# Expert blocks of 120 slots instead of 128 in a mixture-of-experts loop on one core

## The chip, the cores and the metric

The kernel runs on one core of a Trainium2 chip, as one program. The metric is the device time of an execution in microseconds. The core has TensorE (PE, with its weight loads shown apart as PEld), VectorE (DVE), ScalarE (ACT), GpSimd (POOL) and SyncE (SP), and 16 DMA engines that serve all queues.

## The reference

Two transformer-like blocks run over 512 tokens of width 1024. The first block (two layers of token mixers and a convolutional feed-forward part) and the state-space mixer of the second block are untouched by the change. What matters is the mixture of experts at the end of the second block:

```python
logits = xt @ router_w + router_b                # 512 tokens, 32 experts
top_val, top_idx = lax.top_k(logits, 4)
gates = softmax(top_val)
...                                              # tokens sorted by expert, cut into blocks of 128 slots
hb = x_pad[toks] @ w1[e] + b1[e]                 # 1024 -> 2048, even columns gate, odd columns value
g_part = minimum(hb[..., ::2], 7.0)
u_part = clip(hb[..., 1::2], -7.0, 7.0)
act = g_part * sigmoid(1.702 * g_part) * (u_part + 1)
y = (act @ w2[e] + b2[e]) * slot_gate            # 1024 -> 1024
out = zeros.at[slot_tok].add(y)                  # back to the tokens
```

Empty slots point to a padding row and have gate 0, so how many slots a block has changes nothing in the result.

## The kernel before

All of the program lies in `build`; the five engines each have a function in which their instructions stand in order, and semaphores tie them together. The first 2257 us compute everything up to the router. Then comes the loop over expert blocks, one block of 128 slots in each turn; the number of blocks is found on the chip. Every expert has at least one block, and one more for each further 128 tokens (`n_blk`, L2457 to L2463, with the count compared to 128, 256 and 384).

**A turn.** A block needs 24 weight tiles of 128 x 1024 f32 (512 KB each): 8 for the first half of `w1`, 8 for the second, 8 for `w2`. SP loads them into a ring of 8 (`load`, L419 to L427), each as soon as the tile 8 places before it has been split (`s_lo`). A weight tile is split into a high part in fp32r and a remainder: ScalarE rounds it into `w_hi` (`round_tile`, L1668 to L1673), VectorE subtracts to `w_lo` (`rest_of_tile`, L2511 to L2515). There are six pairs of `w_hi` and `w_lo` (`SPLITS`), so the split can be six tiles ahead of TensorE. The tokens' rows are split in the same way (`xg_hi`, `xg_lo`). TensorE then makes three products for each tile, in two halves of 512 columns, six matmuls in all (`product`, L1144 to L1152):

```python
for p, (l, r) in enumerate(((left_hi, hi), (left_hi, lo), (left_lo, hi))):
    for n in range(2):
        ins = nc.tensor.matmul(out[n][:], l[:, k, :], r[:, n * 512:(n + 1) * 512], start=False,
                               stop=(k, p) == (KD - 1, 2))
```

The stationary operand is `l[:, k, :]`: 128 rows of the contraction by 128 slots. The moving operand is the weight tile, 512 columns at a time. The slots are therefore the columns of the stationary operand and the partitions of the result. The bias is one more matmul with a selecting operand `sel` (L1140). After the first 8 tiles VectorE and ScalarE make the first half of the SwiGLU (`swiglu`, L2537 to L2551, and `sigmoid`, L1693) while TensorE works on the next 8; four transposes (`act_turned`, L1154 to L1160) bring it into the layout of a stationary operand, and the split gives `act_hi` (L1702) and `act_lo` (L2557). The second half goes the same way beside the `w2` tiles. The orders of VectorE and ScalarE are written out by hand: tiles up to number 12 are split before the first SwiGLU half, and so on; an instruction that waits holds up all behind it on its engine.

**Routing of the next block.** TensorE finds the tokens and gates of the next block by four small matmuls with the one-hot `pick` (`meta_of_slots`, L1090). GpSimd (`route`, L536 to L567) turns them into row numbers, gathers 128 rows of 4 KB from `x_rows` by an indirect DMA (L495), builds the `pick` of the block after it (L558) and `sel`, and, after ScalarE has written `y_slot` (L1732), adds its 128 rows to `y_rows` in HBM by an indirect DMA with an add (L565). TensorE transposes the gathered rows (`x_turned`, L1097 to L1103) near the end of the turn, and the split gives the next `xg_hi` (L1724) and `xg_lo` (L2577). The last block is not added in HBM but by a matmul with `last_rows` (L1207, L2589).

**Before the loop.** VectorE counts blocks and builds the table of blocks (L2450 to L2507); TensorE takes the rows of the first block by a matmul with `pick_first` (L1111); GpSimd builds the second block's `pick` (L524). `x_rows` and `y_rows` have 1024 rows, of which the upper 512 are for empty slots; `x_rows`' upper half and all of `y_rows` are cleared from a zeroed `padc` early in the program (SP at L416, GpSimd at L460), and VectorE waits for both clears at L1859 and L1860 before it goes on with L1863.

Of the kernel before, what the change touches and what calls it, by code (L numbers as in the profile page):

```python
# [9 lines left out]
P = 128  # L10
T = 512
# [39 lines left out]
ROWS_X = 2 * T  # L51
# [4 lines left out]
MAX_BLOCKS = T * TOP_K // P + EXPERTS  # L56
# [79 lines left out]
def build(nc, io, marks, found):  # L136
    with ExitStack() as ctx:
# [203 lines left out]
        slots = region(P)  # L341
# [6 lines left out]
        slot_row = region(TB)  # L348
        token_row = region(TB)
        iota = region(T)  # L350
# [106 lines left out]
        def _(pool):  # L457
# [17 lines left out]
            pool.dma_start(iota, io["iota"]).then_inc(s_iota, 16)  # L475
# [4 lines left out]
            nc.gpsimd.iota(slot_row, pattern=[[P, TB]], base=T, channel_multiplier=1,  # L480
                           allow_small_or_imprecise_dtypes=True).then_inc(pool_done, did.up())
# [8 lines left out]
            nc.gpsimd.tensor_copy(sel, idents[:, 0:1].to_broadcast([P, P])).then_inc(pool_done,  # L490
                did.up(("first_sel",)))
# [22 lines left out]
            def block_of(i, ahead):  # L514

                e = pool.value_load(table[0:1, 0, bass.ds(i + ahead, 1)], min_val=0, max_val=EXPERTS - 1)
                return e, pool.value_load(table[0:1, 1, bass.ds(i + ahead, 1)], min_val=0, max_val=TB - 1)
# [9 lines left out]
            nc.gpsimd.tensor_tensor(row_next, meta[:, 0:1], slot_row[:, 0:1], ALU.add).then_inc(pool_done, did.up())  # L527
            nc.gpsimd.tensor_tensor(gate_next, meta[:, 1:2], meta[:, 2:3], ALU.add).then_inc(pool_done, did.up())
            pool.wait_ge(pool_done, did.n)
            nc.gpsimd.tensor_copy(idx_next, row_next).then_inc(pool_done, did.up(("first_route",)))  # L530
# [5 lines left out]
            def route(i, more):  # L536
# [3 lines left out]
                nc.gpsimd.tensor_copy(gate_cur, gate_next).then_inc(moe_pool_done, turn_did.up(("gate_cur",)))  # L540
                nc.gpsimd.tensor_copy(idx_cur, idx_next).then_inc(moe_pool_done, turn_did.up())
                if more:
# [4 lines left out]
                    nc.gpsimd.tensor_tensor(row_next, meta[:, 0:1], slot_row[:, bass.ds(j, 1)],  # L547
                        ALU.add).then_inc(moe_pool_done, turn_did.up())
                    pool.wait_ge(moe_pool_done, own_turn(i, turn_did))
                    nc.gpsimd.tensor_tensor(gate_next, meta[:, 1:2], meta[:, 2:3], ALU.add).then_inc(moe_pool_done,  # L550
                        turn_did.up())
                    nc.gpsimd.tensor_copy(idx_next, row_next).then_inc(moe_pool_done, turn_did.up())
# [4 lines left out]
                    for b in range(TB):  # L557
# [3 lines left out]
                    nc.gpsimd.tensor_copy(sel, idents[:, bass.ds(e, 1)].to_broadcast([P, P])).then_inc(  # L561
# [3 lines left out]
                    nc.gpsimd.indirect_dma_start(out=y_rows[:, :], out_offset=bass.IndirectOffsetOnAxis(ap=idx_cur,  # L565
                        axis=0), in_=y_slot, in_offset=None, compute_op=ALU.add).then_inc(s_put, 16)
# [9 lines left out]
        def _(pe):  # L576
# [513 lines left out]
            def meta_of_slots():  # L1090

                for b in range(TB):
                    ins = nc.tensor.matmul(banks[7][:, 0:4], pick[:, b, :], picks_e[:, b, :], start=b == 0,
                                           stop=b == TB - 1)
# [1679 lines left out]
```

## Time and profile before

| what | us |
|---|---|
| median of 3 runs | 3496.17 (3493.56 to 3497.44) |
| profiled execution, its own time | 3500.01 |
| span of its profile (first to last instruction) | 3498.2 |
| TensorE matmul busy | 3311.9 (95% of the span) |
| VectorE busy | 2430.2 (69%) |
| ScalarE busy | 1686.2 (48%) |
| GpSimd busy | 490.5 (14%) |
| mean granted TensorE clock | 0.971 |

The page of the profile gives busy times, a line of 40 slices with a digit for the busy share in tenths, the DMA queues, the chain of work that ended last, and groups of equal instructions with their mean time and the idle time before them. `L1150` is line 1150 of the kernel. Matmuls are pipelined, and a record of one is longer than its share of the cadence: the distance between starts tells the pace.

### The profile page before, as it was taken

The page shows a single profiled execution, that of the slowest core. Times are in us where ns is not written, and L with a number is a line of the kernel's source. Part 1 is how long each engine was busy: PE and PEld are TensorE (multiplying, and loading weights), DVE is VectorE, ACT ScalarE, POOL GpSimd, SP SyncE. Part 2 cuts the span into 40 slices and gives each one's busy share as a digit, 9 for nine tenths or more (in the row PEclk, how much of TensorE's full clock was granted, in tenths as well). Part 3 has the DMA queues.
Part 4 walks back from the last instruction along what each step waited for, and adds up shares of the span by engine and source line. Part 5 has one row for each costly group of instructions (what it writes and reads, how often), then busy time and mean ns, then how long its engine had stood idle before and what let it go on. Part 6 is the DMA issues. An engine that isn't in the chain of part 4 may idle for free.

```text
span 3498.2 us, 42721 instructions
## 1 busy us (share of the span) xinstructions
PE 3311.9 (95%) x13182; PEld 2291.0 (65%) x13182; DVE 2430.2 (69%) x2947; ACT 1686.2 (48%) x2237; POOL 490.5 (14%) x625
## 2 busy tenths in 40 slices
PE   8979999999889999989999989799999999999997
PEld 3454587774353777755645654587888778878875
DVE  4774655554854646555548970499999999999996
ACT  3432433232441423232221140388888888888884
POOL 0000000000000000000000000143343443343341
PEclk9989999999989999999999999899999999999999
DMA  5111344321101343321120013399999999999995
GB/s 201 49 31 34 102 136 137 116 90 60 42 25 55 119 133 122 115 91 54 49 74 17 25 52 111 125 355 357 356 374 362 354 365 368 357 367 367 357 366 203
DMA packets 168012, 618.33 MB, mean 177 GB/s; under 512 B 18528, under 2 KB 18656, under 8 KB 167328
## 3 DMA queue, kind: packets, MB, share of 16 engines
q1 hardware_dynamic: 157232, 573.90, 45.5%
q0 software_dynamic: 10672, 43.00, 4.3%
q8 instruction: 66, 1.08, 0.1%
q14 instruction: 42, 0.34, 0.0%
HBM read 587.99 MB, written 28.84 MB: 176 GB/s over the span
## 4 chain that ended last, share of the span: by engine, by line
PE 72%; DVE 15%; issue 5%; ACT 3%; DMA 3%; DVEq 0%; POOL 0%; ACTq 0%; SPq 0%; POOLq 0%
PE bank L592 53%; PE bank L1150 16%; DVE w_part L2514 5%; DMA sb_ring<-in_w 3%; DVE sb_rstd L1770 1%; DVE sb_work L1808 1%; DVE sb_work L2547 1%; PE bank L1140 1%; DVE sb_work L2542 1%; ACT w_part L1673 1%; DVE sb_work L2544 1%; PE bank L1101 1%; PE bank L1158 1%; DVE sb_work L1956 0%; DVE sb_work L2270 0%
## 5 line engine op out<-in xcount | busy, mean ns | idle before, releaser
L2514 DVE TENSOR_TENSOR w_part<-sb_ring,w_part 128x1024 fp32r<-128x1024 f32 x762 | 890.4, 1225 | 66.1 <-ACT w_part L1673 65.4
L1673 ACT ACTIVATE w_part<-sb_ring 128x1024 fp32r<-128x1024 f32 x762 | 771.1, 1053 | 84.6 <-PE bank L1150 44.4
L1150 PE MATMUL bank<-w_part,xg_hi 128*128 128x512 f32 x2048 | 564.3, 397 | 0.0
L592 PE MATMUL bank<-h_hi,split_part 128*128 128x512 f32 x1408 | 445.0, 401 | 7.9 <-ACT h_hi L1431 7.9
L1150 PEld LDWEIGHTS bank<-w_part,xg_hi 128*128 128x128 f32 x2048 | 383.2, 188 | 88.8
L592 PE MATMUL bank<-sb_work,sb_ring 128*128 128x512 f32 (+2 forms) x840 | 315.4, 532 | 10.6 <-DVE sb_work L1786 10.6
L1150 PE MATMUL bank<-w_part,xg_lo 128*128 128x512 f32 x1024 | 321.3, 395 | 0.0
L592 PEld LDWEIGHTS bank<-h_hi,split_part 128*128 128x128 f32 x1408 | 266.4, 190 | 80.0 <-issue 15.6
L1150 PE MATMUL bank<-w_part,act_hi 128*128 128x512 f32 x1024 | 285.0, 400 | 1.7 <-DVE act_lo L2557 0.6
L592 PE MATMUL bank<-sb_hT,sb_ring 128*128 128x512 f32 x576 | 265.4, 619 | 11.7 <-ACT sb_hT L1251 11.7
L592 PE MATMUL bank<-h_lo,split_part 128*128 128x512 f32 x704 | 272.7, 394 | 0.0
L592 PEld LDWEIGHTS bank<-sb_work,sb_ring 128*128 128x128 f32 (+1 forms) x840 | 159.2, 192 | 156.7 <-issue 137.3
L592 PE MATMUL bank<-act_hi_ff,split_part 128*128 128x512 f32 x704 | 229.3, 407 | 5.7 <-DVE act_lo_ff L2129 5.7
L1424 ACT ACTIVATE split_part<-sb_ring 128x1024 fp32r<-128x1024 f32 x136 | 142.7, 1052 | 178.0 <-PE bank L592 178.0
L592 PE MATMUL bank<-sb_work 128*128 128x64 f32 (+7 forms) x1000 | 195.4, 400 | 31.2 <-DVE sb_work L2005 16.6
L1150 PEld LDWEIGHTS bank<-w_part,xg_lo 128*128 128x128 f32 x1024 | 192.8, 188 | 46.3
L592 PEld LDWEIGHTS bank<-sb_hT,sb_ring 128*128 128x128 f32 x576 | 114.4, 200 | 159.7 <-issue 157.6
L1150 PEld LDWEIGHTS bank<-w_part,act_hi 128*128 128x128 f32 x1024 | 187.6, 188 | 45.1 <-issue 4.1
L1481 ACT ACTIVATE sb_work<-bank 128x512 f32<-128x512 f32 x88 | 52.7, 599 | 310.5 <-PE bank L592 296.9
L592 PE MATMUL bank<-sb_xT,sb_ring 128*128 128x512 f32 (+2 forms) x416 | 181.5, 619 | 11.7 <-ACT sb_xT L1251 11.7
L592 PEld LDWEIGHTS bank<-sb_work 128*128 128x128 f32 (+3 forms) x1000 | 127.8, 207 | 82.6 <-issue 21.9
L2087 DVE TENSOR_TENSOR split_part<-sb_ring,split_part 128x1024 fp32r<-128x1024 f32 x136 | 165.9, 1221 | 19.5 <-ACT split_part L1424 19.1
(357 smaller groups left out, 4477.3 us busy)
## 6 DMA issues: line engine op xcount, KB each, us to landing
sb_ring<-in_w SPq DMA_DIRECT2D x768, 512.0 KB, 7.9
sb_ring<-in_wstream SPq DMA_DIRECT2D x304, 512.0 KB, 3.5
y_rows<-sb_padc POOLq DMA_DIRECT2D x1, 4096.0 KB, 17.5
sb_xT<-in_x SPq DMA_DIRECT2D x4, 512.0 KB, 6.8
x_rows<-sb_padc SPq DMA_DIRECT2D x1, 2048.0 KB, 10.2
residual<-sb_hT POOLq DMA_DIRECT2D x1, 2048.0 KB, 6.5
sb_hT<-residual POOLq DMA_DIRECT2D x1, 2048.0 KB, 8.1
x_rows<-sb_work SPq DMA_DIRECT2D x1, 2048.0 KB, 7.0
```

The costliest lines, as they stand in the source:

```text
L592: ins = nc.tensor.matmul(out, l, r, start=start, stop=stop)
L1101: ins = nc.tensor.transpose(out[:, k * P:(k + 1) * P], block_rows[:, (half * 4 + k) * P:(half * 4 + k + 1) * P], ident)
L1140: ins = nc.tensor.matmul(out[n][:], sel, biases[:, at + n * 512:at + (n + 1) * 512], start=True, stop=False)
L1150: ins = nc.tensor.matmul(out[n][:], l[:, k, :], r[:, n * 512:(n + 1) * 512], start=False, stop=(k, p) == (KD - 1, 2))
L1158: ins = nc.tensor.transpose(banks[6 + half][:, k * P:(k + 1) * P], u_part[:, half, k * P:(k + 1) * P], ident)
L1424: nc.scalar.activation(split_hi[t % NSPLIT], ring[:, n % RING, :], ACT.Copy).then_inc(act_done, did.up(("w_hi", l, t)))
L1481: nc.scalar.activation(ubuf[:, i % 4, 1:T + 1], bank_of("up", l, c, v)[:], ACT.Copy).then_inc(act_done, did.up(("free", "up", l, c, v), (" ...
L1673: nc.scalar.activation(w_hi[t % SPLITS], ring[:, t % RING, :], ACT.Copy).then_inc(s_hi, 1)
L1770: nc.vector.reciprocal(out, out).then_inc(dve_done, did.up())
L1808: nc.vector.scalar_tensor_tensor(out=dst[c], in0=a, scalar=b, in1=dst[c], op0=ALU.mult, op1=ALU.add).then_inc(dve_done, did.up())
L2087: nc.vector.tensor_tensor(split_lo[t % NSPLIT], ring[:, n % RING, :], split_hi[t % NSPLIT].bitcast(F32), ALU.subtract).then_inc(dve_done, ...
L2514: nc.vector.tensor_tensor(w_lo[t % SPLITS], ring[:, t % RING, :], w_hi[t % SPLITS].bitcast(F32), ALU.subtract).then_inc(s_lo, 1)
```

## The change

A block has `SLOTS = 120` slots. The tokens of an expert are cut into windows of 120, of which 512 tokens need `WINDOWS = 5` instead of 4. Whatever has one column for each slot gets 120 columns instead of 128; whatever has one partition for each slot is used on 120 partitions. In the PSUM banks a group of 120 columns still starts every 128 columns. The table of blocks has room for 50 instead of 48 blocks, and `x_rows` and `y_rows` have 1152 instead of 1024 rows.

```diff
-ROWS_X = 2 * T
+SLOTS = 120
+WINDOWS = -(-T // SLOTS)
+ROWS_X = T + -(-WINDOWS * SLOTS // P) * P
-MAX_BLOCKS = T * TOP_K // P + EXPERTS
+MAX_BLOCKS = -(-T * TOP_K // SLOTS) + EXPERTS
...
-        xg_hi, xg_lo = parts("xg_hi", KD, P), parts("xg_lo", KD, P)
-        act_hi, act_lo = parts("act_hi", KD, P), parts("act_lo", KD, P)
-        pick = parts("pick", TB, P)
-        sel = parts("sel", 1, P)[:, 0, :]
+        xg_hi, xg_lo = parts("xg_hi", KD, SLOTS), parts("xg_lo", KD, SLOTS)
+        act_hi, act_lo = parts("act_hi", KD, SLOTS), parts("act_lo", KD, SLOTS)
+        pick = parts("pick", TB, SLOTS)
+        sel = parts("sel", 1, SLOTS)[:, 0, :]
...
+            pool.wait_ge(s_iota, 16)
+            nc.gpsimd.tensor_scalar(iota[:, T:], iota[:, 0:WINDOWS * SLOTS - T], float(T), None, ALU.add).then_inc(
+                pool_done, did.up())
...
-                nc.gpsimd.indirect_dma_start(out=block_rows, out_offset=None, in_=x_rows[:, :],
-                    in_offset=bass.IndirectOffsetOnAxis(ap=idx_next, axis=0)).then_inc(s_got, 16)
+                nc.gpsimd.indirect_dma_start(out=block_rows[0:SLOTS, :], out_offset=None, in_=x_rows[:, :],
+                    in_offset=bass.IndirectOffsetOnAxis(ap=idx_next[0:SLOTS, :], axis=0)).then_inc(s_got, 16)
...
-                nc.gpsimd.tensor_copy(slots, iota[:, bass.ds(j * P, P)]).then_inc(mark, turn_did.up())
+                nc.gpsimd.tensor_copy(slots, iota[:, bass.ds(j * SLOTS, SLOTS)]).then_inc(mark, turn_did.up())
...
-                    nc.gpsimd.indirect_dma_start(out=y_rows[:, :], out_offset=bass.IndirectOffsetOnAxis(ap=idx_cur,
-                        axis=0), in_=y_slot, in_offset=None, compute_op=ALU.add).then_inc(s_put, 16)
+                    nc.gpsimd.indirect_dma_start(out=y_rows[:, :], out_offset=bass.IndirectOffsetOnAxis(
+                        ap=idx_cur[0:SLOTS, :], axis=0), in_=y_slot[0:SLOTS, :], in_offset=None, compute_op=ALU.add).then_inc(s_put, 16)
...
-                    ins = nc.tensor.transpose(out[:, k * P:(k + 1) * P],
-                                              block_rows[:, (half * 4 + k) * P:(half * 4 + k + 1) * P], ident)
+                    ins = nc.tensor.transpose(out[:, k * P:k * P + SLOTS], block_rows[0:SLOTS,
+                                              (half * 4 + k) * P:(half * 4 + k + 1) * P], ident[0:SLOTS, 0:SLOTS])
...
-                            ins = nc.tensor.matmul(out[n][:], l[:, k, :], r[:, n * 512:(n + 1) * 512], start=False,
+                            ins = nc.tensor.matmul(out[n][0:SLOTS, :], l[:, k, :], r[:, n * 512:(n + 1) * 512], start=False,
                                                    stop=(k, p) == (KD - 1, 2))
...
-            by_slot = lambda b: banks[b].rearrange("p (k s) -> p k s", s=P)
+            by_slot = lambda b: banks[b].rearrange("p (k s) -> p k s", s=P)[:, :, 0:SLOTS]
...
-            for j in range(1, TB):
+            for j in range(1, WINDOWS):
                 dve.wait_ge(dve_done, did.n)
-                nc.vector.tensor_scalar(above, count, j * P + 0.5, None, ALU.is_gt).then_inc(dve_done,
+                nc.vector.tensor_scalar(above, count, j * SLOTS + 0.5, None, ALU.is_gt).then_inc(dve_done,
                     did.up(("free", "rank")))
...
-                    pairs = bank_pairs[half][:].rearrange("p (n two) -> p n two", two=2)
-                    u = u_part[:, half, :]
+                    r = slice(0, SLOTS)
+                    pairs = bank_pairs[half][r, :].rearrange("p (n two) -> p n two", two=2)
+                    u = u_part[r, half, :]
```

The lines left out do the same for `meta`, `gate_next`, `idx_next`, `sig`, `g_part`, `y_slot`, `pick_first` and `last_rows`.

## Rows read from the trace of the kernel before

**Rows 1.** The page: busy times, the DMA line of 40 slices, one DMA issue.
```profile
PE 3311.9 (95%) x13182; PEld 2291.0 (65%) x13182; DVE 2430.2 (69%) x2947; ACT 1686.2 (48%) x2237; POOL 490.5 (14%) x625
...
DMA  5111344321101343321120013399999999999995
...
y_rows<-sb_padc POOLq DMA_DIRECT2D x1, 4096.0 KB, 17.5
```

**Rows 2.** Busy time by stretches: the whole loop, a turn without stops, a turn with.
```profile
core 0: us, PE busy (x) PEld busy (x) DVE busy (x) ACT busy (x) POOL busy (x), PEclk, DMA share, GB/s
2257.30:3459.50 1202.20, 1194.72 (x5428) 967.02 (x5428) 1123.02 (x1145) 981.92 (x1107) 468.95 (x592) 1.00 0.98 359
...
2597.17:2634.25 37.08, 37.08 (x171) 30.26 (x171) 35.27 (x37) 30.93 (x36) 14.19 (x19) 1.00 1.01 370
2708.00:2746.30 38.30, 37.72 (x171) 30.09 (x170) 35.37 (x37) 30.75 (x35) 15.99 (x19) 1.00 0.96 355
```

**Rows 3.** Groups by shape, weight loads: count | busy us, mean ns | idle before.
```profile
L1150 PEld LDWEIGHTS bank<-w_part,xg_hi 128*128 128x128 f32 x2048 | 383.2, 188 | 88.8
...
L592 PEld LDWEIGHTS bank<-sb_ring,sb_xT 128*128 128x128 f32 x192 | 36.0, 191 | 42.3 <-issue 42.0
...
L592 PEld LDWEIGHTS bank<-sb_ring,sb_csil 128*2 128x2 f32 x256 | 5.5, 84 | 12.8 <-issue 10.8
...
L592 PEld LDWEIGHTS bank<-sb_work,sb_ring 128*64 128x64 f32 x16 | 1.7, 137 | 0.4
```

**Rows 4.** The chain of waits in the loop: start us, us, what.
```profile
2559.95 11.16 PE bank L1150 x48
...
2663.01 0.44 PE bank L1101 x4
```

**Rows 5.** DMA queues in the loop, 2257 to 3460 us: packets, MB, share.
```profile
q1 hardware_dynamic: 109556, 398.90, 88.0%
q0 software_dynamic: 8928, 32.51, 10.2%
```

**Rows 6.** Waits in the loop: who waited for whom, us in total, times, longest.
```profile
POOL sb_work L504 <- ACT sb_work L1732: 340.6, 31, 12.2
...
DVE w_part L2514 <- ACT w_part L1673: 65.4, 53, 6.4
...
ACT w_part L1673 <- DMA sb_ring<-in_w: 37.4, 79, 2.2
...
PEld bank L1158 <- DVE sb_work L2551: 13.6, 19, 1.0
```

**Rows 7.** Timeline of the weight loads before the loop: start us, us, what.
```profile
2249.33 0.53 PEld L1125 LDWEIGHTS bank<-act_lo 128*128 128x128 f32 x4
```

**Rows 8.** Groups by shape, VectorE and GpSimd.
```profile
L2557 DVE TENSOR_TENSOR act_lo<-bank,act_hi 128x512 fp32r<-128x512 f32 x64 | 43.6, 681 | 0.0
...
L509 POOL COPY sb_work<-sb_work 128x128 f32 x32 | 16.7, 523 | 37.4 <-issue 37.1
...
L2335 DVE TENSOR_TENSOR sb_work<-sb_work,bank 128x384 f32<-128x384 f32 x4 | 2.2, 554 | 0.4
```

**Rows 9.** One line of the kernel, L1863: ns min/median/max, starts, form.
```profile
L1863 DVE TENSOR_TENSOR sb_work<-sb_work,sb_turn_tables x2: 682/682/683, 71.4 to 825.5; 32x512 f32<-32x512 f32 x2
```

**Rows 10.** The chain of waits just before the loop.
```profile
2239.13 0.20 DVE sb_work L2460
...
2239.59 0.20 DVE sb_work L2460
...
2239.88 5.43 PE bank L1111 x32
...
2251.16 4.87 POOL pick L524 x4
```

**Rows 11.** Waits between 60 and 140 us.
```profile
DVE sb_work L1863 <- DMA y_rows<-sb_padc: 24.2, 1, 24.2
DVE sb_work L1880 <- PE bank L592: 11.0, 1, 11.0
```

More of the change, by code:

```diff
@@ L340, in build @@
         idents = region(EXPERTS)
-        slots = region(P)
+        slots = region(SLOTS)
         rank_e = region(TB)
@@ L347, in build @@
         last_rows = turn_tables[:, 0, :]
-        slot_row = region(TB)
+        slot_row = region(WINDOWS)
         token_row = region(TB)
-        iota = region(T)
+        iota = region(WINDOWS * SLOTS)
         logits = rows(TB, EXPERTS + TOP_K)
@@ L474, in _ @@
             pool.wait_ge(pe_done, when("full", "yt", XC - 1))
-            pool.dma_start(iota, io["iota"]).then_inc(s_iota, 16)
+            pool.dma_start(iota[:, 0:T], io["iota"]).then_inc(s_iota, 16)
             for half in range(2):
@@ L516, in block_of @@
                 e = pool.value_load(table[0:1, 0, bass.ds(i + ahead, 1)], min_val=0, max_val=EXPERTS - 1)
-                return e, pool.value_load(table[0:1, 1, bass.ds(i + ahead, 1)], min_val=0, max_val=TB - 1)
+                return e, pool.value_load(table[0:1, 1, bass.ds(i + ahead, 1)], min_val=0, max_val=WINDOWS - 1)
             e, j = block_of(0, 1)
@@ L560, in route @@
                     pool.wait_ge(moe_pe_done, in_turn(i, "y_bias", more=more))
-                    nc.gpsimd.tensor_copy(sel, idents[:, bass.ds(e, 1)].to_broadcast([P, P])).then_inc(
+                    nc.gpsimd.tensor_copy(sel, idents[:, bass.ds(e, 1)].to_broadcast([P, SLOTS])).then_inc(
                         moe_pool_done, turn_did.up(("sel",)))
@@ L1092, in meta_of_slots @@
                 for b in range(TB):
-                    ins = nc.tensor.matmul(banks[7][:, 0:4], pick[:, b, :], picks_e[:, b, :], start=b == 0,
+                    ins = nc.tensor.matmul(banks[7][0:SLOTS, 0:4], pick[:, b, :], picks_e[:, b, :], start=b == 0,
                                            stop=b == TB - 1)
@@ L1124, in _ @@
             for b in range(TB):
-                ins = nc.tensor.matmul(banks[7][:, 0:4], pick_first[:, b, :], picks_e_first[:, b, :], start=b == 0,
+                ins = nc.tensor.matmul(banks[7][0:SLOTS, 0:4], pick_first[:, b, :], picks_e_first[:, b, :], start=b == 0,
                                        stop=b == TB - 1)
@@ L1139, in bias @@
                     for n in range(2):
-                        ins = nc.tensor.matmul(out[n][:], sel, biases[:, at + n * 512:at + (n + 1) * 512], start=True,
+                        ins = nc.tensor.matmul(out[n][0:SLOTS, :], sel, biases[:, at + n * 512:at + (n + 1) * 512], start=True,
                                                stop=False)
@@ L1206, in _ @@
                     pe.wait_ge(moe_act_done, in_turn(last, "y_kept", m // 4, more=False))
-                mm(out[:], y_slot[:, m * P:(m + 1) * P], last_rows, True, False)
+                mm(out[:], y_slot[0:SLOTS, m * P:(m + 1) * P], last_rows[0:SLOTS, :], True, False)
                 if m == 0:
@@ L1684, in _ @@
             act.wait_ge(pe_done, when("first_meta"))
-            nc.scalar.activation(meta, banks[7][:, 0:4], ACT.Copy).then_inc(act_done, did.up(("first_meta_kept",)))
+            nc.scalar.activation(meta[0:SLOTS, :], banks[7][0:SLOTS, 0:4], ACT.Copy).then_inc(act_done, did.up(("first_meta_kept",)))
             act.wait_ge(dve_done, when("table"))
@@ L1709, in expert_block @@
                     act.wait_ge(moe_pe_done, in_turn(i, "meta", more=more))
-                    nc.scalar.activation(meta, banks[7][:, 0:4], ACT.Copy).then_inc(moe_act_done,
+                    nc.scalar.activation(meta[0:SLOTS, :], banks[7][0:SLOTS, 0:4], ACT.Copy).then_inc(moe_act_done,
                         turn_did.up(("meta_kept",)))
@@ L2452, in _ @@
             for b in range(TB):
-                nc.vector.tensor_scalar(pick_first[:, b, :], iota[:, 0:P], rank[:, b, 0:1], None,
+                nc.vector.tensor_scalar(pick_first[:, b, :], iota[:, 0:SLOTS], rank[:, b, 0:1], None,
                     ALU.is_equal).then_inc(dve_done, did.up(("first_pick",)))
@@ L2481, in _ @@
             dve.wait_ge(dve_done, did.n)
-            nc.vector.tensor_scalar(tab[:, 1:2], tab[:, 1:2], -float(T), TB - 1.0, ALU.add, ALU.min).then_inc(dve_done,
+            nc.vector.tensor_scalar(tab[:, 1:2], tab[:, 1:2], -float(T), WINDOWS - 1.0, ALU.add, ALU.min).then_inc(dve_done,
                 did.up(("block_table",)))
@@ L2508, in _ @@
             dve.wait_ge(dve_done, did.n)
[L2509 removed]
+            by_slot = lambda b: banks[b].rearrange("p (k s) -> p k s", s=P)[:, :, 0:SLOTS]
             def rest_of_tile(i, t):
@@ L2546, in swiglu @@
                     dve.wait_ge(moe_dve_done, own_turn(i, turn_did))
-                    nc.vector.scalar_tensor_tensor(out=u, in0=u, scalar=1.0, in1=g_part, op0=ALU.add,
+                    nc.vector.scalar_tensor_tensor(out=u, in0=u, scalar=1.0, in1=g_part[r, :], op0=ALU.add,
                         op1=ALU.mult).then_inc(moe_dve_done, turn_did.up())
@@ L2588, in _ @@
             dve.wait_ge(moe_pool_done, in_turn(last, "gate_cur", more=False))
-            nc.vector.tensor_scalar(last_rows, iota, row_next, None, ALU.is_equal).then_inc(dve_done,
+            nc.vector.tensor_scalar(last_rows[0:SLOTS, :], iota[0:SLOTS, 0:T], row_next[0:SLOTS, :], None, ALU.is_equal).then_inc(dve_done,
                 did.up(("last_rows",)))
```

37 lines of the change are left out of this document (18 added, 19 removed).

## The prediction, made before the changed kernel ran

> **What bounds the kernel now.** I read the page first, then the busy time by stretches, the waits of the expert loop, the chain of waits, the DMA queues and last the groups by shape. The page [rows 1] shows TensorE busy for 95% of the span and, from about 2257 us on, the 16 DMA engines at 90% or more in every slice: that stretch is the loop over expert blocks, and the change lies there almost alone. The loop takes 1202.2 us [rows 2]. It runs 32 turns: each turn loads 64 `xg_hi` operands at L1150, and there are 2048 [rows 3]. So a turn is 1202.2/32 = 37.57 us on average.
>
> Two things are nearly tied in a turn. The first is TensorE: in the turn 2597.17 to 2634.25 it never stops, and that turn takes 37.08 us [rows 2]. In such a turn 48 products take 11.16 us [rows 4], 232.5 ns each; 144 products and 6 bias matmuls at this cadence make 34.9 us, the rest are transposes and the small `meta` product. The second is DMA. In the loop the weight queue is busy for 88.0% and the gather and scatter queue for 10.2% of 1203 us [rows 5]. The weights are 398.9 MB, 31.7 turns of 12.58 MB: 1058.6/31.7 = 33.4 us a turn. The gathers and scatters are 31 of each: 122.7/31 = 3.96 us a turn. Together the engines need 37.35 us a turn, more than TensorE's 37.08. So TensorE sets the pace in most turns and DMA sets the average: weights fall behind, ScalarE waits for them (37.4 us in all), VectorE waits for ScalarE (65.4 us), the SwiGLU comes late, and TensorE stops before the L1158 transposes, 13.6 us in 19 waits [rows 6]. A turn with such stops takes 38.3 us [rows 2]. The sum fits: 32 x 37.08 = 1186.6 and 13.6 make 1200.2 of the 1202.2 us; the rest is the slower first turn.
>
> **The change, part by part.** *Number of blocks.* Every expert has at least one block, so 32 turns mean that no expert has more than 128 tokens. The reference's router, applied to its inputs, gives 118 tokens to the two fullest experts. 120 slots hold that: still 32 turns, the same weight bytes, the same matmuls. Cost 0.
>
> *Narrower stationary operands (150 loads of 128 columns become 120 in every turn).* A load takes 188 ns with 128 columns, and f32 loads of 128, 64 and 2 columns take 191, 137 and 84 [rows 3]: 0.84 ns a column, so a load gets 6.7 ns shorter. Does the cadence follow? A load takes 188 of 232.5 ns, and where the matmuls between them stream only 4 columns, four such loads take 0.53 us [rows 7], one every (0.53 - 0.19)/3 = 0.113 us. So loads could come twice as fast as the products use them, and I take a gain of 0. Bounds: 0 if the cadence is set by the 512 streamed columns, and 150 x 6.7 ns = 1.0 us off TensorE's turn if it follows the load one to one. A loss is possible if the odd width loads more slowly. The f32 row of the same width has 191 ns against 188: this row shows no special speed that 128 columns enjoy here. The Trainium skill speaks against the change at this point (TensorE: Matmul & The Clock Gate, "Weight-path perf modes"): it says a fast load is switched on only when there are exactly 128 weights and the type is not FP32. By that rule a load of 120 would lose what it measures as about a factor of 2; the trace speaks against such a mode being on, so the sum goes without it.
>
> *Narrower moving operands.* The 16 transposes of a turn stream 120 instead of 128 columns; four of them take 0.44 us [rows 4], 0.11 each; 6% of 16 x 0.11 is at most 0.11 us off TensorE's turn. Taken as 0, because DMA sets the average.
>
> *VectorE and ScalarE.* `act_lo`, `xg_lo` and their high parts shrink from 512 to 480 columns. VectorE: 681 ns at 512 and 554 at 384 [rows 8] is 1 ns a column, 32 ns each, 4 a turn: 0.13 us of about 35.3 us busy [rows 2]. The SwiGLU keeps its 512 columns on 120 partitions: no gain, since 32 partitions cost as much as 128 (682 ns in [rows 9] beside 681). Worth nothing by itself; it helps VectorE to catch up.
>
> *GpSimd.* `pick`, `slots` and `sel` get narrower and fewer descriptors are written. GpSimd waits 340.6 us for ScalarE in the loop [rows 6], so this is hidden both ways.
>
> *Gather and scatter.* 120 rows of 4 KB instead of 128, twice a turn. The queue has 8928 packets [rows 5], 144 for each of the 62 transfers: the 128 rows and 16 others, so the rows seem spread evenly. If the saved rows lighten all engines alike, 3.96 x 8/128 = 0.25 us a turn, 31 x 0.25 = 7.7 us of DMA time. Bounds: -7.7 us, and 0 if the fullest engine keeps its rows (first rival). I take -5.8, three quarters: the stall that it can remove is 13.6 us and larger than it, but a part of the stall is the lag of a ring of 8 tiles and not engine time (share 0.96 in the stalled turn, [rows 2]).
>
> *Before the loop.* Token ranks are now cut in 5 windows: one more compare and add on VectorE, 2239.59 - 2239.13 = 0.46 us [rows 10]. The last compare frees the rank bank, for which TensorE waits before L1111, and from there the chain runs on to the first block: +0.46 us. The 4 picks of GpSimd (4.87 us, same chain) lose up to 6% of it: -0.26 us by columns. The longer `iota` needs one GpSimd operation behind a new wait for its load; behind it are `idents` and `sel`, and GpSimd then idles 37.1 us before L509 [rows 8], which covers it. The x_rows and y_rows clears grow by 0.5 MB each. VectorE waits for the y_rows clear (17.5 us to landing [rows 1], so about +2.2), but after the work behind that wait it waits 11.0 us for TensorE at L1880 [rows 11]: hidden; without this cover it would cost 2.2 us. The x_rows clear stands in SP's queue ahead of weight loads, and 8 tiles are in stock: hidden, at worst 1.4 us at 360 GB/s. Together +0.2 us, bounds -0.3 to +4.
>
> *Sum.* -5.8 + 0.2 = -5.6 us. The profiled execution took 3500.01 us (span 3498.2 and 1.8 around it), so 3494.4 for it; the median of the runs is 3.84 us lower, which gives **3490.5 us**.
>
> **The rivals.**
> *The fullest engine keeps eight rows.* If 120 rows go out as eight on 15 engines and none on the same sixteenth, every weight tile still waits for engines that carry 16 extra rows a turn, the need stays 37.35 us and nothing is gained: 3496.4 with the +0.2. For it: 120 = 15 x 8, and 128 rows are eight per engine now. Against it: nothing in the trace; if the idle engine changes from transfer to transfer, the gain comes back. The Trainium skill (DMA: Bandwidth & Descriptors, "Why a DMA increments its semaphore by 16 and not by 1") says the engine count is the largest divisor of the row count up to 16, which would be 15, with a start that moves on; for some copies it tells of a fixed spread. No row here shows either.
>
> *The cadence follows the load.* TensorE's turn falls to about 36.1 us, and DMA alone sets the pace at 37.35 - 0.25 = 37.10: (37.57 - 37.10) x 31 = 14.6 at most, so 7 to 14 us gained, about 3485. For it: a new load starts with every product, so the two repeat together. Against it: the loads that come every 113 ns [rows 7].
>
> *Slower: the rows pile up on fewer engines.* The place is the spread of the indirect transfers, the price 3.96/16 = 0.247 us for each row of an engine's turn. On 8 engines, 15 rows each and 30 a turn: 33.4 + 7.4 = 40.8 us a turn, +3.4 x 31 = +107 us, 3603. On 12 engines it is 20 a turn, 38.3 us, +31 us, 3527. It decides from the point where an engine carries more than eight rows of a transfer. For it: 120 does not divide by 16. Against it: 120 divides by 15.
>
> *A 33rd block.* If an expert had over 120 tokens, every such expert would add 37.1 us: 3527. Against it: 118.
>
> **How the numbers follow.** Forecast 0.50 (own range 3487.5 to 3493.5), fullest engine 0.24, cadence 0.16, piling up 0.07, a 33rd block 0.02, slower loads 0.01. 0.2% of 3496.2 is 7.0 us, about what a measurement of this kernel can tell from no change. Faster than 3489.2: 0.16 of the cadence case and about 0.14 of the forecast, 0.30. Slower by over 7.0: 0.07 + 0.02 + 0.01 = 0.10, taken as 0.09, since part of the 0.07 may be small. Same: 0.61. The range goes from 3484 (into the cadence case) to 3498 (the first rival with its start costs); what is left out is the slow cases and the lowest of the cadence case.
>
> **What would show it.** Right: 32 turns; products still at 232 ns; load time about 181 ns; L1158 waits of TensorE down from 13.6 to about 8 us; the gather queue's share down from 10.2% by a sixteenth. The first rival: the same 13.6 us. The second: 48 products in under 11 us. The third: gathers and scatters that land much later than before. The forecast is wrong if the loop changes by more than 8 us either way, or if the change is found outside the loop.

## The result, and the profile after

The changed kernel takes 3507.44 us (median of 9 runs, 3504.02 to 3512.39), the kernel before 3497.44 us (9 runs on the same chip, 3491.99 to 3504.02). The ratio is 1.0028, with an interval of 1.0019 to 1.0037: slower by about 10 us. The forecast was 3490.5 us with a range of 3484 to 3498, so it missed on the far side of its range.

First the same stretch as in [rows 2], the loop. It takes 1208.7 us against 1202.2, and the two profiled executions differ by 5.2 us (3505.18 and 3500.01), so all of that loss is in it. By the busy times TensorE works 9.5 us less in it and stands idle for 23.5 us instead of 7.5. The second row is the turn with the shortest wait for the gather; the longest turn takes 38.65 us.

```profile
core 0: us, PE busy (x) PEld busy (x) DVE busy (x) ACT busy (x) POOL busy (x), PEclk, DMA share, GB/s
2256.30:3465.00 1208.70, 1185.22 (x5428) 931.83 (x5428) 1121.12 (x1145) 980.31 (x1108) 431.97 (x592) 1.00 1.00 355
2861.17:2898.42 37.25, 37.04 (x172) 29.12 (x170) 35.19 (x37) 31.04 (x35) 13.53 (x19) 1.00 1.02 366
```

The weight loads of the products (groups by shape, the loop; they answer to [rows 3]). There are still 2048 of the first kind, so still 32 turns, and one takes 182 ns instead of 188:

```profile
L1155 PEld LDWEIGHTS bank<-w_part,xg_hi 128*120 128x120 f32 x2048 | 369.3, 182 | 99.2
```

The waits of the loop (who waited for whom, us in total, times, longest), which answer to [rows 6]:

```profile
POOL sb_work L509 <- ACT sb_work L1737: 367.9, 31, 12.8
...
DVE w_part L2519 <- ACT w_part L1678: 66.9, 65, 6.3
...
PEld bank L1106 <- DMA sb_work<-x_rows,sb_work: 29.1, 30, 1.9
PE bank L1106 <- DMA sb_work<-x_rows,sb_work: 22.4, 30, 1.6
...
ACT w_part L1678 <- DMA sb_ring<-in_w: 3.8, 14, 0.9
```

Two things have changed places. ScalarE's waits for weights are down from 37.4 us to 3.8, and TensorE's stops behind the SwiGLU (13.6 us before) have no row any more. In their place TensorE waits in 30 of the 31 turns that fetch rows (all but the first) ahead of the transposes of `x_turned` (L1106): 29.1 us on its loads and 22.4 us on its matmuls. In the kernel before this wait does not exist.

The reason shows in the gather itself. First the kernel before, then the kernel after (the tile `x_rows` in the loop; the last row is the time from issue to landing; under the kernel before nobody is listed as having waited):

```profile
L495 POOL DMA_INDIRECT sb_work<-x_rows,sb_work x31: 1038/1634/1885, 2275.7 to 3404.8; - x31
...
DMA to landing us min/median/max: 7.4/8.3/9.0
```

```profile
L500 POOL DMA_INDIRECT sb_work<-x_rows,sb_work x31: 1518/1664/1871, 2275.7 to 3410.5; - x31
...
  PEld bank L1106: 29.1, 30
  PE bank L1106: 22.4, 30
...
DMA to landing us min/median/max: 8.9/9.8/10.8
```

A gather of 120 rows lands 1.5 us later than one of 128, although it moves less and GpSimd spends the same time on it. The matmuls lose 22.4/30 = 0.75 us a turn, so the kernel before had about 1.5 - 0.75 = 0.75 us to spare (0.5 by the waits of the loads): the gather was just in time. The DMA queues of the loop, beside [rows 5]:

```profile
q1 hardware_dynamic: 109496, 398.67, 88.7%
q0 software_dynamic: 8928, 30.48, 11.2%
```

The gather and scatter queue moves 30.48 MB instead of 32.51, in the same 8928 packets, and is busy for longer: 11.2% instead of 10.2%.

### The profile page after: what moved, and what is told of

Its sections match the earlier page's. It is cut to its first block, busy times and chain, and to the rows that moved or that the text cites. A ratio compares the mean times of both kernels' runs of the same rounds, so it can differ in the third digit from the quotient of the medians.

```text
span 3503.4 us, 42724 instructions
## 1 busy us (share of the span) xinstructions
PE 3301.0 (94%) x13182; PEld 2253.1 (64%) x13182; DVE 2428.7 (69%) x2949; ACT 1684.6 (48%) x2237; POOL 454.1 (13%) x626
## 3 DMA queue, kind: packets, MB, share of 16 engines
q0 software_dynamic: 10800, 41.49, 4.7%
## 4 chain that ended last, share of the span: by engine, by line
PE 55%; issue 22%; POOL 10%; DVE 8%; ACT 2%; POOLq 2%; DMA 0%; DVEq 0%; ACTq 0%; SPq 0%
PE bank L597 53%; POOL pick L563 2%; POOL y_rows L570 1%; DVE sb_rstd L1775 1%; POOL sb_work L509 1%; DVE sb_work L1813 1%; POOL sb_work L515 1%; POOL picks_e L516 1%; PE bank L1155 1%; POOL sb_work L555 1%; POOLq L522 1%; POOL sb_work L557 1%; POOLq L521 1%; POOL sb_work L552 1%; POOL sel L566 0%
## 5 line engine op out<-in xcount | busy, mean ns | idle before, releaser
L1155 PE MATMUL bank<-w_part,xg_hi 128*120 128x512 f32 x2048 | 560.3, 395 | 0.0
L1155 PEld LDWEIGHTS bank<-w_part,xg_hi 128*120 128x120 f32 x2048 | 369.3, 182 | 99.2
L1155 PE MATMUL bank<-w_part,xg_lo 128*120 128x512 f32 x1024 | 319.2, 393 | 0.0
L1155 PE MATMUL bank<-w_part,act_hi 128*120 128x512 f32 x1024 | 284.7, 400 | 0.6 <-DVE act_lo L2563 0.6
L1155 PEld LDWEIGHTS bank<-w_part,xg_lo 128*120 128x120 f32 x1024 | 185.8, 181 | 51.9
L1155 PEld LDWEIGHTS bank<-w_part,act_hi 128*120 128x120 f32 x1024 | 180.9, 182 | 46.7 <-DVE w_part L2519 1.1
```

Of the source, the lines that this page charges most:

```text
L1155: ins = nc.tensor.matmul(out[n][0:SLOTS, :], l[:, k, :], r[:, n * 512:(n + 1) * 512], start=False, stop=(k, p) == (KD - 1, 2))
```

## The experiments

Three theories were put to the chip. **A**: the gather of 120 rows lands late, and that wait is the whole loss; the rest of the change gains a little. **B**: the narrower operands or the work around them lose the time, and the wait for the gather only shows it. **C**: 120 uneven rows make the DMA engines slower as a whole, so the weights suffer too. Ratios are to the kernel before on the same chip. A time without a ratio is a single execution; executions of one kernel spread over some 0.3% (3484.53 to 3497.32 us in the first run below), so a difference of under 10 us from a single one says little.

**1. The gather alone, in both directions.** In the kernel after, the gather gets back its 128 rows (the last 8 fetch padding):

```diff
+            nc.gpsimd.tensor_copy(idx_next, slot_row[:, 0:1]).then_inc(pool_done, did.up())
...
-                nc.gpsimd.indirect_dma_start(out=block_rows[0:SLOTS, :], out_offset=None, in_=x_rows[:, :],
-                    in_offset=bass.IndirectOffsetOnAxis(ap=idx_next[0:SLOTS, :], axis=0)).then_inc(s_got, 16)
+                nc.gpsimd.indirect_dma_start(out=block_rows, out_offset=None, in_=x_rows[:, :],
+                    in_offset=bass.IndirectOffsetOnAxis(ap=idx_next, axis=0)).then_inc(s_got, 16)
```

> Blocks of 120 slots, but the gather fetches 128 rows again; the last 8 go to partitions that nobody reads. Theory A (a gather of 120 rows is slower and lands about 1.5 us later, and TensorE waits for it at the transposes of the gathered rows in every turn): gather back from 9.8 to about 8.3 us to landing, the waits there (22.4 us in the changed kernel) nearly gone, some SwiGLU waits back (up to the 13.6 us of before), time 3486 to 3497, about 10 to 20 us under the changed kernel. Theory B (the loss lies in the narrower products, transposes or 120-partition instructions): no change from the changed kernel, 3507. The 8 rows more cost at most 0.12 us of DMA time in a turn.

Measured: 3488.82 us, ratio 0.9986 (0.9977 to 0.9995), as theory A had it. The gather lands after 8.3 us, one wait of 0.2 us is left for it, and the queue is back under its old share (31.50 MB):

```profile
q0 software_dynamic: 8928, 31.50, 9.7%
```

Going back to 128 rows in the gather alone thus gives 0.42% (1.0028 to 0.9986, 15 us) and leaves a kernel that beats both. The other direction is the kernel before with a gather of 120 rows and nothing else changed (rows 120 to 127 of the block are zeros; no token lies there):

```diff
+            nc.gpsimd.memset(block_rows[96:128, :], 0.0).then_inc(pool_done, did.up())
...
-                nc.gpsimd.indirect_dma_start(out=block_rows, out_offset=None, in_=x_rows[:, :],
-                    in_offset=bass.IndirectOffsetOnAxis(ap=idx_next, axis=0)).then_inc(s_got, 16)
+                nc.gpsimd.indirect_dma_start(out=block_rows[0:120, :], out_offset=None, in_=x_rows[:, :],
+                    in_offset=bass.IndirectOffsetOnAxis(ap=idx_next[0:120, :], axis=0)).then_inc(s_got, 16)
```

> The kernel before with blocks of 128 slots, and only its gather cut to 120 rows (the last 8 slots of a block, empty for these inputs, get zero rows). Theory A: the gather lands 1.5 us later as in the changed kernel, TensorE waits for it in every turn, about 0.7 us each; 3503 to 3512. Theory B: same as before, 3497.

Measured: 3516.91 us, ratio 1.0064 (1.0048 to 1.0081), 5 us above the range of theory A and far from B's. The waits of its loop:

```profile
PEld bank L1103 <- DMA sb_work<-x_rows,sb_work: 28.9, 27, 2.2
ACT w_part L1675 <- DMA sb_ring<-in_w: 28.0, 57, 2.2
```

The same wait, made by this one size alone. B falls: the gather's row count is enough to cause the loss, and undoing it enough to remove it. But the waits for weights stayed at 28.0 us here, so C was not out.

**2. Late, or heavy?** If only the landing time matters (A), an earlier gather of 120 rows costs nothing; if it holds up the engines (C), issuing it earlier does not cure that. In `route`, GpSimd waits for the last scatter and only then finds the next block's row numbers. The gather does not need that wait; the copies of gate and index do:

```diff
-                after(turn_did, 0, (moe_pool_done, own_turn(i, turn_did)), (s_put, i * 16 + 16))
-                nc.gpsimd.tensor_copy(gate_cur[0:SLOTS, :], gate_next[0:SLOTS, :]).then_inc(moe_pool_done, turn_did.up(("gate_cur",)))
-                nc.gpsimd.tensor_copy(idx_cur[0:SLOTS, :], idx_next[0:SLOTS, :]).then_inc(moe_pool_done, turn_did.up())
                 if more:
...
+                    nc.gpsimd.tensor_copy(idx_new[0:SLOTS, :], row_next[0:SLOTS, :]).then_inc(moe_pool_done, turn_did.up())
...
+                    gather()
+                after(turn_did, 0, (moe_pool_done, own_turn(i, turn_did)), (s_put, i * 16 + 16))
+                nc.gpsimd.tensor_copy(gate_cur[0:SLOTS, :], gate_next[0:SLOTS, :]).then_inc(moe_pool_done, turn_did.up(("gate_cur",)))
+                nc.gpsimd.tensor_copy(idx_cur[0:SLOTS, :], idx_next[0:SLOTS, :]).then_inc(moe_pool_done, turn_did.up())
+                if more:
...
-                    nc.gpsimd.tensor_copy(idx_next[0:SLOTS, :], row_next[0:SLOTS, :]).then_inc(moe_pool_done, turn_did.up())
...
-                    gather()
+                    nc.gpsimd.tensor_copy(idx_next[0:SLOTS, :], idx_new[0:SLOTS, :]).then_inc(moe_pool_done, turn_did.up())
```

It was run with 120 rows, with 128 rows, and on the kernel before. From issue to the `x_turned` transposes there are then 10.8 us (median of the turns, 120 and 128 rows alike) instead of 9.0 with the 128-row gather at its old place and 9.2 in the kernel before: it comes 1.6 to 1.8 us earlier, and not the 3 us that were expected.

> The kernel after, its 120-row gather kept, but issued before GpSimd waits for the last addition to y_rows: the wait for the scatter, and the copies of gate and index that it guards, come behind the gather. In the kernel after, the index is known at 14 us of a turn (ACT's copy of meta) and the gather is issued at 20.1 us; here it should be issued about 3 us earlier, at 16 to 17.5 us. Theory A (the late landing is all that costs): the landing stays 9.5 to 10.2 us, no wait at the gathered rows is left (under 2 us in 31 turns, against 29.1), and the time falls to that of the 128-row gather, 3484 to 3491 us. Theory C (120 uneven rows hold up the DMA engines as a whole, the weights with them): the waits go from the gathered rows to the weights, ACT behind in_w rises above 25 us from 3.8, and the time stays at 3498 to 3510.

> The early gather of the run before, and 128 rows in it. Theory A: with 8.3 us to landing and a gather some 3 us earlier there is slack of 3 us in place of 0.3, so the time is that of the 128-row gather alone, or up to 2 us less where single turns were late: 3483 to 3489 us, and within 2 us of the early 120-row gather. Theory C: 10 us or more below the early 120-row gather.

> The kernel before (blocks of 128) with nothing but the gather issued ahead of the wait for the scatter. It tells whether blocks of 120 are worth anything beside the earlier gather (with both, a gather of 128 rows in blocks of 120 took 0.9975 of the kernel before). If the 8.3 us gather was in time before (no wait at the gathered rows in its trace): 3489 to 3497 us, ratio 0.998 to 1.000, and the narrower blocks are what gave the rest. If the earlier gather alone gives it: 0.9975, 3486 to 3490 us.

| kernel | gather where it was | gather earlier |
|---|---|---|
| blocks of 128, gather of 128 rows | 1 | 1.0005 (0.9996 to 1.0014) |
| blocks of 120, gather of 120 rows | 1.0028 (1.0019 to 1.0037) | 0.9995 (0.9983 to 1.0008) |
| blocks of 120, gather of 128 rows | 0.9986 (0.9977 to 0.9995) | 0.9975 (0.9966 to 0.9984) |

The middle row, moved earlier, from its own trace: the landing is as late as ever, but only one turn still waits. (The landing row here, and those of the two odd counts in part 4, also count two DMAs of `x_rows` from before the loop, which set its smallest and largest values; the median is that of the gathers.)

```profile
  PEld bank L1109: 0.3, 1
...
DMA to landing us min/median/max: 7.0/10.1/11.5
```

So A holds for the larger part: with its wait gone the gather of 120 rows gives back 0.33% (1.0028 to 0.9995). The expectation of 3484 to 3491 us was missed, though (3493.78), and the early 128-row kernel (3489.49) lies between what the two theories gave for it: 0.20% still lies between 120 and 128 rows when both are early. There C has a share. The queue rows of the two (early 120, early 128), and ScalarE's waits for weights:

```profile
q0 software_dynamic: 8928, 30.48, 11.2%
...
ACT w_part L1681 <- DMA sb_ring<-in_w: 33.2, 84, 1.8
```

```profile
q0 software_dynamic: 8928, 31.50, 9.7%
...
ACT w_part L1683 <- DMA sb_ring<-in_w: 22.2, 62, 2.0
```

More DMA time for less data, and 11 us more of waiting for weights. The packets show it directly. The traces keep each DMA packet with its time; while an early gather of 120 rows runs, its packets of 4 KB take 251 ns and the weights' 241 (medians), while one of 128 rows runs 161 and 162, and outside gathers and scatters the weights' take 159 in both. So a gather of 120 rows slows the weights beside it, as C says, but only for the 4 us or so of each turn in which it runs. That the kernel after has so few waits for weights (3.8 us) fits TensorE's standing still for the gather in every turn, in which the weights catch up; no run tested that alone.

The first row of the table says that the earlier gather alone is worth nothing in the kernel before, where it was just in time. So in the last kernel the narrower blocks, with a scatter of 120 rows, are worth 0.9975 against 1.0005: 0.30%, some 10 us. The early 128-row kernel (3489.49 us) is the best one found; whether it beats the 128-row gather at its old place is within the intervals.

**3. The scatter.** The 128-row gather as in the first experiment, and 128 rows in the scatter as well (zeros added to rows of padding):

> The kernel after with gather and scatter of 128 rows (the last 8 rows of the scatter add zeros to rows of padding, different from each other). Theory A, which says that the scatter is not on the path: the same as with the 128-row gather alone, 3485 to 3491 us, scatter landing 9.9 to 10.3 us, as in all kernels so far. The rival (a scatter of 120 rows costs as a gather of 120 does, in the shadow of the weights): 3 us or more faster, and a scatter that lands in under 9.5 us.

Measured: 3492.17 us, ratio 0.9983 (0.9974 to 0.9992). That is 1 us over the range of theory A, the same as with the 128-row gather alone within the intervals, and not the 3 us faster of the rival; the scatter lands after 9.9 us in both. Its queue row shows what 8 rows of a scatter weigh, 10.2% against 9.7%:

```profile
q0 software_dynamic: 8928, 32.51, 10.2%
```

The prediction priced a sixteenth of the scatter's half, 0.3%; it is 0.5%, so 8 rows fewer do lighten the scatter. Its packets of 4 KB take 327 ns (median) with 120 rows as with 128; only the gather's price for a row changes.

**4. What makes a gather of 120 rows slow?** The kernel after with other counts, one execution each. Where the count is under 118, tokens in the slots above it are left out (zeros take their place).

> Blocks of 120 slots with a gather of 112 rows (7 for each of 16 engines); slots 112 to 119 get zero rows, which leaves out up to 6 tokens of the two fullest experts. If 120 rows are slow because they do not divide by 16: landing at 8.3 us or less, rows as quick as in the kernel before, no waits at the gathered rows. If any gather of fewer than 128 partitions is slow: landing 9 us or more and waits stay.

> The kernel after with a gather of 96 rows: tokens in slots 96 and up of a block are left out (zeros take their place). It tells whether a gather is slow because 120 is uneven or because it is under 128. 96 is 6 rows for each of 16 engines. If the cost is per row and even, the landing is under that of 128 rows, 7 to 8 us; if any count under 128 is slow, as 112 rows were with 9.1 us, 8.3 to 9 us (112 to 96 takes one row of 7 from each engine). No waits at the gathered rows under 8.5 us; time 3486 to 3492 us.

> The kernel after with a gather of 64 rows: tokens in slots 64 and up of a block are left out (zeros take their place). Per row and even: 5.5 to 6.5 us to landing. With a price for being under 128 rows, as between 128 and 112: 6.5 to 7.5 us. A landing over 8 us would say that the rows are not what sets it. No wait at the gathered rows; the queue's share about 8%; time 3483 to 3490 us.

> The kernel after with a gather of 119 rows; the fullest expert has 118 tokens, so nothing is left out. It asks what makes the gather of 120 late. Gathers of 64, 96, 112, 120 and 128 rows landed after 8.0, 8.8, 9.1, 9.8 and 8.3 us: among those under 128, about 0.03 us for each row. By that line (theory C: any count under 128 pays, and each row its share): 9.7 to 10 us, the waits at the gathered rows 20 to 32 us as in the kernel after, 3500 to 3510 us. The rival of the prediction (rows pile up on fewer engines when the count divides badly; 119 is 7 x 17): with 17 rows on each of 7 engines, 17/8 of the row time, over 14 us to landing, waits at the gathered rows over 100 us, and 3590 us or more.

> The kernel with the 128-row gather in blocks of 120, with 127 rows in the gather. By the line of 64 to 120 rows: 10 us to landing, waits at the gathered rows over 25 us, 3503 to 3513 us; one row fewer than 128 then costs 15 us or more. If only the number of rows counted: 8.2 us and 3488 us. The rival (127 has no divisor, so all rows on one engine): over 20 us to landing, and a kernel hundreds of us longer.

112 divides by 16 and still lands late (9.1 us), so dividing by 16 is not what makes a gather of 128 quick. With 96 rows the landing (8.8 us) came where *any count under 128 is slow* had put it, the time 3 us under its range. With 64 rows the expectation was missed: 8.0 us to landing against 7.5 at most, and a queue share of 8.9% against about 8%. The queue's packets in the loop with 112, 96 and 64 rows:

```profile
q0 software_dynamic: 8432, 29.46, 10.4%
```

```profile
q0 software_dynamic: 7936, 27.43, 9.8%
```

```profile
q0 software_dynamic: 6944, 23.37, 8.9%
```

and, over the whole span, with 119 and 127 rows, where the kernel after has 10800 packets:

```profile
q0 software_dynamic: 15264, 41.38, 4.6%
```

```profile
q0 software_dynamic: 69824, 42.62, 4.2%
```

The packets tell how the rows are spread. The 31 scatters keep 144 each, 4464. So a gather has (8432 - 4464)/31 = 128 packets with 112 rows, 112 with 96, 80 with 64, and 144 with 128 and with 120. For 119 and 127 the surplus over 10800 gives 288 and 2048. All of these are 16 times (n + 1), with n = 4, 6, 7, 8, 8, 17 and 127. Read n as the rows of the fullest engine: 119 rows go as 17 on each of 7 engines, and all 127 on one; 120 go as 8 on 15.

The last two columns of the table are medians over 4 KB packets in the kept traces: those of the gather, and those of the weights that start while a gather runs. The times with 120 and 128 rows are medians of 9 and 12 executions.

| rows | rows of the fullest engine | landing, us | TensorE's load wait for it, us | time, us | packet of the gather, ns | packet of the weights beside it, ns |
|---|---|---|---|---|---|---|
| 64 | 4 | 8.0 | 0 | 3485.96 | 256 | 207 |
| 96 | 6 | 8.8 | 2.6 | 3483.43 | 229 | 212 |
| 112 | 7 | 9.1 | 8.4 | 3490.71 | 225 | 214 |
| 120 | 8 | 9.8 | 29.1 | 3507.44 | 248 | 238 |
| 119 | 17 | 13.7 | 146.8 | 3694.32 | 254 | 244 |
| 127 | 127 | 35.6 | 830.8 | 4368.45 | 159 | 166 |
| 128 | 8 | 8.3 | 0.2 | 3488.82 | 161 | 162 |

The last two odd counts, from their traces (119, then 127):

```profile
  PEld bank L1108: 146.8, 31
...
DMA to landing us min/median/max: 7.0/13.7/14.7
```

```profile
  PEld bank L1108: 830.8, 31
...
DMA to landing us min/median/max: 7.0/35.6/37.3
```

Both expectations by number of rows alone (9.7 us for 119, 10 us for 127) were wrong, and the rival from the prediction was right, in the time as well (its landing for 119, over 14 us, came as 13.7). The Trainium skill (DMA: Bandwidth & Descriptors, "Why a DMA increments its semaphore by 16 and not by 1") states this rule: as many engines as the largest divisor of the count up to 16. The packets agree with it in all seven cases, 127 on one engine among them. The waits are not all of the two longest times: TensorE stands idle in every turn there, and the granted clock of the stretch from 2257 to 3465 us was 0.79 with 127 rows and 0.93 with 119, against 1.00 in the kernel after; its records hold full and half clock alone (2.4 and 1.2 GHz), so these are means of the two. The first row is with 119 rows, the second with 127:

```profile
2257.00:3465.00 1208.00, 1087.49 (x4702) 854.98 (x4703) 977.39 (x992) 856.20 (x965) 394.20 (x526) 0.93 0.91 309
```

```profile
2257.00:3465.00 1208.00, 728.01 (x3182) 572.30 (x3183) 659.80 (x673) 576.82 (x652) 302.42 (x362) 0.79 0.60 210
```

With the spread known, the landing follows the rows of the fullest engine: 4, 6, 7, 8 and 17 rows give 8.0, 8.8, 9.1, 9.8 and 13.7 us, about 0.4 us a row. By that line 128 rows, eight on each engine as with 120, should land after some 9.7 us, and they land after 8.3, 1.4 us sooner. The packets say why the two differ at the same eight rows: with 128 rows those of the gather and of the weights beside it are hardly slower than the weights' elsewhere in the loop (159 ns), with 120 they are slower by 87 and 76 ns. Eight rows with one weight packet to each make 8 x (87 + 76) ns = 1.3 us of the 1.4 to 1.5, an estimate. The line does not reach to 127 rows on one engine, whose packets are not slowed either: (35.6 - 8.0)/(127 - 4) is 0.22 us a row. So a count under 128 alone does not slow the packets. All counts that spread over 7 to 16 engines without being 128 do; why is open, and no run here separates it further. The forecast lost the quick packets without knowing that they were there.

**5. The stationary width.** The kernel before with 64 columns in place of 128 in all products but the last of each group; slots 64 to 127 are left out of those products.

```diff
-                            ins = nc.tensor.matmul(out[n][:], l[:, k, :], r[:, n * 512:(n + 1) * 512], start=False,
+                            w = P if (k, p) == (KD - 1, 2) else 64
+                            ins = nc.tensor.matmul(out[n][0:w, :], l[:, k, 0:w], r[:, n * 512:(n + 1) * 512], start=False,
                                                    stop=(k, p) == (KD - 1, 2))
```

> The kernel before with 64 stationary columns in place of 128 in all products of the expert loop but the last of each accumulation group: slots 64 to 127 are left out of those products, so their rows hold a part of the sum alone. It prices what the narrower stationary operand gives. Contention (the cadence of 232.5 ns is the 512 moving columns at the granted clock, and a load takes a tenth of what it lasts from it; 188 to 182 ns of load gave 0.7 ns): the load falls to about 135 ns and the cadence to 226 to 229 ns, the floor of a turn from 37.07 to some 36.3 us, if the weights come as fast. One to one (load and products in series, a rival of the prediction): 232.5 less 54, about 179 ns, and the loop bound by its weights at once. Nothing at all: 232 ns and 3493 us.

The load falls to 135 ns as expected, the cadence does not (groups by shape, then the chain of waits):

```profile
L1151 PEld LDWEIGHTS bank<-w_part,xg_hi 128*64 128x64 f32 x2048 | 274.6, 135 | 187.4 <-issue 0.6
```

```profile
3343.20 11.08 PE bank L1151 x48
```

48 products take 11.16 us at 128 columns [rows 4], 11.09 at 120 (below, the early gather of 128) and 11.08 at 64: 232.5, 231.0 and 230.8 ns each. Contention in proportion to the load, expected at 226 to 229, is wrong, and so is one to one. The load does not set the pace: it fell by 53 ns from 128 columns to 64, the cadence by 1.7 ns, and 120 columns already get 1.5 of these. Whether the 512 streamed columns set it was not tried; no run varied them. The time was 3493.72 us, the 3493 of *nothing at all*.

```profile
3261.85 11.09 PE bank L1160 x48
```

## Why the prediction was wrong

**Number of blocks, right.** 32 turns, 2048 loads of a kind.

**Narrower stationary operands, right in kind, size off by 0.15 us a turn.** The load went to 182 ns (181 worked out). The gain taken was 0, with bounds of 0 and 1.0 us. A turn without stops went from 37.08 [rows 2] to 36.81 us where the gather does not disturb it (19 of 31 turns of the early 128-row kernel), some 8 us over the loop. By the starts of the matmuls 0.15 us of this is the 144 products (33.74 to 33.59 us). The rival *the cadence follows the load* falls by the 64-column run, and *slower loads* by the 182 ns.

**Narrower moving operands: small, but not hidden.** Four transposes went from 0.44 to 0.41 us, the 16 of an undisturbed turn from 1.50 to 1.42 by their starts. Those 0.08 us (bound 0.11, taken as 0) are in the 36.81. **VectorE and ScalarE:** nothing here contradicts that their gain is hidden.

**Before the loop: nothing to see.** The first turn starts at 2256.3 us and not later than before; the added 0.2 us is below what a run shows.

**Gather and scatter, the step that failed.** It read: 8 rows fewer lighten all engines alike, -5.8 us, bounds -7.7 and 0. For the scatter the weight was right in kind (0.5% of the loop's engine time against 0.3%). For the gather four things were wrong in it:
- The upper bound was 0: nothing in the trace excluded that a gather of 120 rows is slower, and none of its rows had that size. The run with 120 rows alone measured it: +0.64% on the kernel before.
- A packet's time was assumed to stay. With 120 rows the gather's packets take 248 ns instead of 164, and the weights' beside it 238 instead of 162, so the queue's share rose from 10.2% to 11.2% where a sixteenth less was forecast.
- The spread was assumed to be even. 8928 packets after as before say that the fullest engine keeps eight rows. That is the premise of the first rival, which had priced no more than the lost gain.
- Both were priced only as engine time. The gather is also a link in a chain: issued by GpSimd at 2616.46 us of the stopless turn of [rows 2], landed 8.2 us later, at 2624.7, with the `x_turned` transposes at 2625.78. Below are its issue and its reader; they stood in the trace of before and were not read. In this turn they leave 1.1 us between landing and transposes, so a landing 1.5 us later stops TensorE. The sign that was to prove the forecast, fewer waits at the SwiGLU transposes, came (13.6 us to none), but from this new wait and not from lighter engines.

```profile
2616.46 1.76 POOL L495 DMA_INDIRECT sb_work<-x_rows,sb_work  x1 [0.49 <-issue]
```

```profile
2625.78 0.60 PE L1101 MATMUL bank<-sb_consts,sb_work 128*128 128x128 f32 x4
```

**The slower rival, right in its mark and wrong in its mechanism for this count.** It had named "gathers and scatters that land much later"; the gathers do, the scatters don't. Its mechanism, rows piled on few engines, is real with 119 and 127 rows; 120 has the divisor 15 and escapes it. Its price of 31 us and more was for that. What came was in between and not listed: the same eight rows on the fullest engine, but in slower packets.

**The sums by run.** The gather of 120 costs 0.42% (from 0.9986 to 1.0028), the rest of the change gains 0.14% at the old place: together the +0.28% measured. In the other order the gather of 120 costs 0.64% (on the kernel before) and the rest gains 0.36%, so the two effects do not simply add. That the kernel is slower is clear of the noise: the interval of the ratio begins at 1.0019.

## What to carry to other kernels

Keep the row count of an indirect gather at 128 here even where fewer rows are wanted, and let the surplus rows fetch padding; if it must be cut, never choose a count without a divisor near 16 (119 and 127 cost 0.2 and 0.9 ms here). Multiples of 16 (64, 96 and 112) landed after 8.0 to 9.1 us, with packets slower than those of 128 rows. A transfer has two prices, the engine time that it takes and the moment at which it lands; for each DMA that a change touches, read its issue, its landing and the first instruction that needs it, and note the slack. Bound an unmeasured size from both sides, above all where the old size is a round number.

## What the runs showed of the hardware that was not expected

- A gather of 128 rows of 4 KB lands after 8.3 us, one of 120 after 9.8, of 112 after 9.1 and of 96 after 8.8. The scatter with an add has no such step (10.1 us with 128 in the kernel before, 10.1 with 120 in the kernel after). The step goes with slower packets, the gather's own and those of another queue beside it (table in part 4).
- One row fewer than 128 in a gather takes the landing from 8.3 to 35.6 us and the kernel from 3488.82 to 4368.45.
- The product of 512 columns takes 232.5 ns with 128 stationary columns, 231.0 with 120, 230.8 with 64.
- In an undisturbed turn of 120 slots the 128-row gather at its old place has 36.97 us and the early one 36.81, with no wait for the gather in either: the difference lies at the last 24 products of the turn (the first of them starts 0.16 us after the last transpose instead of 0.03), and its cause was not tried. The place of the gather alone is not it: the stopless turn of the kernel before has the shorter 5.57 us with the gather at its old place.

```profile
3220.67 5.73 PE bank L1157 x24
```

```profile
3292.63 5.57 PE bank L1160 x24
```

```profile
2628.22 5.57 PE bank L1150 x24
```
